# RWKV-7 chunk recurrence: steps that accumulate in PSUM on N, with M in 64 columns

### Which function is being tuned?

```python
def rwkv7_scan(r, logw, k, v, kk, a, s0):
    def step(s, inp):
        rt, wt, kt, vt, kkt, at = inp
        sa = jnp.einsum('bhij,bhj->bhi', s, -kkt)
        s = (s * jnp.exp(wt)[:, :, None, :] + sa[..., None] * (kkt * at)[:, :, None, :]
             + vt[..., None] * kt[:, :, None, :])
        y = jnp.einsum('bhij,bhj->bhi', s, rt)
        return s, y
    xs = tuple(t.transpose(1, 0, 2, 3) for t in (r, logw, k, v, kk, a))
    s_fin, y = lax.scan(step, s0, xs)
    return y.transpose(1, 0, 2, 3), s_fin
```

### What does the change do?

M is kept in 64 columns for both heads, where it was a block diagonal of 128; a step is one matmul for each head, with `start=False`, onto the place in PSUM where N was made, and VectorE then multiplies the sum by the decay. N and its decayed copy `rnw` are gone. z is no longer made beside M but in the banks of Y, and is read there after Y's copies; the keys of the next pair are summed after the second step instead of before the first, and the pieces of the first two steps come after it.

```diff
@@ -273,8 +273,7 @@
         rtq = sb("rtq", [P, 2, 2, 3, 3, C], L)
         rgh = sb("rgh", [P, 2, 3, P], L)
 
-        rmt = sb("rmt", [P, NCH, P], L)
-        rnw = sb("rnw", [P, NCH, 64], L)
+        rmt = sb("rmt", [P, NCH, 64], L)
         rz = sb("rz", [P, T], L)
         ryi = sb("ryi", [P, T], L)
         rst = sb("rst", [P, 11, 64], L)
...
@@ -707,7 +705,7 @@
             def pair(more, ahead):
 
                 def state(c):
-                    return rst[:, 9, :] if c == 8 else rnw[:, 0, :] if c == 1 else rst[:, c, :]
+                    return rst[:, 9 if c == 8 else c, :]
 
                 def square(level, h):
 
...
@@ -761,30 +759,29 @@
                     t["rw_ghs_odd" if h else "rw_ghs"].next(pe)
                     for g, (g0, n) in enumerate(GROUPS):
                         for c, q in chunk_parts(n):
-                            nc.tensor.matmul(ps[r, 2 + c, 160 * g:160 * g + 96], rgh[q, h, g, 0:64], rsb[q, 0, h, g, C:4 * C], start=True, stop=True)
+                            nc.tensor.matmul(ps[r, 2 + c, P * g:P * g + 64], rgh[q, h, g, 0:64], rsb[q, 0, h, g, C:3 * C],
+                                             start=g == 0, stop=False, skip_group_check=True)
                         for c, q in chunk_parts(n):
-                            nc.tensor.matmul(ps[r, 2 + c, 160 * g + 96:160 * g + 160], rsb[q, 0, h, g, C:3 * C], rgh[q, h, g, 64:128],
-                                             start=True, stop=False, skip_group_check=True)
+                            nc.tensor.matmul(ps[r, 2 + c, P * g + 64:P * g + P], rsb[q, 0, h, g, C:3 * C], rgh[q, h, g, 64:128],
+                                             start=False, stop=False, skip_group_check=True)
                         for c, q in chunk_parts(n):
-                            ins = nc.tensor.matmul(ps[r, 2 + c, 160 * g + 96:160 * g + 160], rsb[q, 1, h, g, C:3 * C], rtok[q, g, 2, 64 * h:64 * h + 64],
-                                                   start=False, stop=True, skip_group_check=True)
+                            ins = nc.tensor.matmul(ps[r, 2 + c, P * g + 64:P * g + P], rsb[q, 1, h, g, C:3 * C], rtok[q, g, 2, 64 * h:64 * h + 64],
+                                                   start=False, stop=False, skip_group_check=True)
                 t["rw_mn"].made(ins)
                 for h in range(2):
                     r = slice(64 * h, 64 * h + 64)
                     for g, (g0, n) in enumerate(GROUPS):
                         for c, q in chunk_parts(n):
-                            nc.tensor.matmul(ps[r, (0, 1, 6, 7)[c], C * g:C * g + C], rgh[q, h, g, 64:128], rsb[q, 0, h, g, 3 * C:4 * C],
-                                             start=True, stop=False, skip_group_check=True)
+                            nc.tensor.matmul(ps[r, (0, 1, 6, 7)[c], C * g:C * g + C], rgh[q, h, g, 0:64], rsb[q, 0, h, g, 3 * C:4 * C],
+                                             start=g == 0, stop=False, skip_group_check=True)
                         for c, q in chunk_parts(n):
-                            ins = nc.tensor.matmul(ps[r, (0, 1, 6, 7)[c], C * g:C * g + C], rtok[q, g, 2, 64 * h:64 * h + 64], rsb[q, 1, h, g, 3 * C:4 * C],
-                                                   start=False, stop=True, skip_group_check=True)
+                            nc.tensor.matmul(ps[r, (0, 1, 6, 7)[c], C * g + 96:C * g + P], rgh[q, h, g, 64:128], rsb[q, 0, h, g, 3 * C:4 * C],
+                                             start=False, stop=False, skip_group_check=True)
+                        for c, q in chunk_parts(n):
+                            ins = nc.tensor.matmul(ps[r, (0, 1, 6, 7)[c], C * g + 96:C * g + P], rtok[q, g, 2, 64 * h:64 * h + 64], rsb[q, 1, h, g, 3 * C:4 * C],
+                                                   start=False, stop=False, skip_group_check=True)
                 t["rw_yi"].made(ins)
-                t["rw_yis"].next(pe)
-                if more:
-                    rw_keys()
                 t["rw_mns"].next(pe)
-                if more:
-                    t["rw_kroot"].next(pe)
                 if ahead:
                     s7 = take()
                     s3 = take()
...
@@ -793,15 +790,28 @@
                         t["rw_state"].next(pe, 2)
                     elif c not in (8, 1):
                         t["rw_state"].next(pe)
-                    t["rw_step"].made(nc.tensor.matmul(ps[:, 2 if c == 8 else 0, 0:64], rmt[:, c, :], state(c), start=True, stop=True))
+                    for h in range(2):
+                        r = slice(64 * h, 64 * h + 64)
+                        c0 = P * (c // 4) + 64
+                        ins = nc.tensor.matmul(ps[r, 2 + c % 4, c0:c0 + 64], rmt[r, c, :], state(c)[r], start=False, stop=True, skip_group_check=True)
+                    t["rw_step"].made(ins)
+                    if c == 8:
+                        continue
+                    if c == 1:
+                        t["rw_yis"].next(pe)
+                        t["rw_zs"].next(pe)
+                        if more:
+                            rw_keys(0)
                     if ahead:
-                        k = c % 8
-                        ins = rw_piece(s7, 7, (k,))
-                        if k == 7:
-                            t["unit_used"].made(ins)
-                        ins = rw_piece(s3, 3, (k,))
-                        if k == 7:
-                            t["unit_used"].made(ins)
+                        for k in ((0, 1) if c == 1 else (c,)):
+                            ins = rw_piece(s7, 7, (k,))
+                            if k == 7:
+                                t["unit_used"].made(ins)
+                            ins = rw_piece(s3, 6, (k,))
+                            if k == 7:
+                                t["unit_used"].made(ins)
+                if more:
+                    t["rw_kroot"].next(pe)
                 t["rw_state"].next(pe)
                 for c in range(NCH):
                     for h in range(2):
...
@@ -1315,13 +1325,13 @@
                 t["rw_gh"].k += 1
                 t["rw_yi"].next(act)
                 for b, c in ((0, 0), (6, 2)):
-                    A(ryi[:, 0:256].rearrange("p (g c t) -> p c g t", g=2, c=4)[:, c:c + 2], ps[:, b:b + 2, 0:64].rearrange("p c (g t) -> p c g t", g=2), ACT.Copy)
-                t["rw_yis"].made(A(ryi[:, 256:T], ps[:, 0, 64:96], ACT.Copy))
+                    A(ryi[:, 0:256].rearrange("p (g c t) -> p c g t", g=2, c=4)[:, c:c + 2], ps[:, b:b + 2, 96:160].rearrange("p c (g t) -> p c g t", g=2), ACT.Copy)
+                t["rw_yis"].made(A(ryi[:, 256:T], ps[:, 0, 160:192], ACT.Copy))
                 if more:
-                    rw_root()
+                    rw_root(0)
                 if ahead:
                     rw_block(0, 7)
-                    rw_block(1, 3)
+                    rw_block(1, 6)
                 t["rw_final"].next(act)
                 t["rw_out"].made(A(rw_out[:, :, p, :], ps[0:64, 2, 0:256].rearrange("p (s k) -> p s k", s=2), ACT.Copy))
                 t["rw_centred"].next(act)
...
@@ -1789,27 +1799,24 @@
                     pro_mix(p + 1)
                     pro_key(p + 1)
                 t["rw_mn"].next(dve)
-                m = ps[:, 2:6, 0:480].rearrange("p c (g x) -> p g c x", g=3)
-                decay = rexp[:, 0, p, :].rearrange("p (c t) -> p c t", t=C)[:, :, C - 1:C]
-                for h in range(2):
-                    r = slice(64 * h, 64 * h + 64)
-                    tt(rmt[r, 8, r], m[r, 2, 0, 0:64], K("ident", 64 * h, 64)[r], ALU.add)
-                tt(rnw[:, 8, :], m[:, 2, 0, 96:160], decay[:, 8, :].to_broadcast([P, 64]))
-                tt(rz[:, 256:T], m[:, 2, 0, 64:96], rkeep[:, 1, 256:T], ALU.add)
-                tt(rnw[:, 0:8, :].rearrange("p (g c) v -> p g c v", g=2), m[:, 0:2, :, 96:160], decay[:, 0:8, :].rearrange("p (g c) o -> p g c o", g=2).to_broadcast([P, 2, 4, 64]))
-                for h in range(2):
-                    r = slice(64 * h, 64 * h + 64)
-                    tt(rmt[r, 0:8, r].rearrange("p (g c) v -> p g c v", g=2), m[r, 0:2, :, 0:64], K("ident", 64 * h, 64)[r].unsqueeze(1).unsqueeze(1).to_broadcast([64, 2, 4, 64]), ALU.add)
-                t["rw_mns"].made(tt(rz[:, 0:256].rearrange("p (g c t) -> p g c t", g=2, c=4), m[:, 0:2, :, 64:96],
-                                    rkeep[:, 1, 0:256].rearrange("p (g c t) -> p g c t", g=2, c=4), ALU.add))
-                t["rw_mns"].wait(dve)
-                if more:
-                    pro_floor()
+                m = ps[:, 2:6, 0:384].rearrange("p c (g x) -> p g c x", g=3)
+                decay = rexp[:, 0, p, :].rearrange("p (c t) -> p c t", t=C)[:, :, C - 1]
+                tt(rmt[:, 8, :], m[:, 2, 0, 0:64], K("ident64"), ALU.add)
+                tt(rmt[:, 0:8, :].rearrange("p (g c) v -> p g c v", g=2), m[:, 0:2, :, 0:64], K("ident64").unsqueeze(1).unsqueeze(1).to_broadcast([P, 2, 4, 64]), ALU.add)
```

(25 more changed lines are left out.)

### What does the profiler show before the change?

How to read it: one execution, slowest core, us unless ns; L and a number is a source line. 1 busy time by engine, 2 the same in 40 slices (tenths; PEclk the granted TensorE clock), 3 DMA queues, 4 the chain that set the end, 5 groups by cost and what they waited for, 6 DMA issues and landing times.

```text
span 1745.2 us, 43985 instructions
## 1 busy us (share of the span) xinstructions
PE 1645.1 (94%) x20093; PEld 1258.9 (72%) x20093; DVE 329.9 (19%) x757; ACT 238.6 (14%) x449; POOL 90.3 (5%) x113
## 2 busy tenths in 40 slices
PE   6998887877999999999998989999999999999997
PEld 4786776655777777777776778777777777777774
DVE  2435555220000011203212121000000100000002
ACT  2622111010000001112110021000001110101101
POOL 0000000530000000000000010000000000000070
PEclk9988776889999999989999968999999999999999
DMA  5321120597433444333332176999999999999994
GB/s 145 101 69 50 39 75 2 178 362 260 139 126 109 135 147 141 121 109 120 108 121 95 43 286 236 419 406 424 419 424 417 424 418 423 417 421 421 418 411 201
DMA packets 167361, 409.02 MB, mean 234 GB/s; under 512 B 9963, under 2 KB 95554, under 8 KB 167171
## 3 DMA queue, kind: packets, MB, share of 16 engines
q1 hardware_dynamic: 151398, 364.20, 54.5%
q0 software_dynamic: 10720, 35.35, 5.7%
q10 hardware_dynamic: 5180, 8.55, 1.7%
HBM read 373.12 MB, written 34.95 MB: 234 GB/s over the span
## 4 chain that ended last, share of the span: by engine, by line
PE 89%; DMA 4%; DVE 3%; issue 2%; ACT 1%; SPq 0%; DVEq 0%; ACTq 0%
PE ps L500 30%; PE ps L1063 24%; PE ps L1087 12%; PE ps L885 5%; PE ps L664 2%; DMA ring<-in_ffn_w 2%; PE ps L1092 2%; PE ps L1034 1%; DMA xring<-in_moe_w 1%; PE ps L524 1%; DMA ring<-in_ab_w_out 1%; PE ps L796 1%; PE ps L608 1%; PE ps L756 1%; PE ps L966 1%
## 5 line engine op out<-in xcount | busy, mean ns | idle before, releaser
L1063 PEld LDWEIGHTS ps<-hx,xring 128*64 128x64 f32 x11264 | 431.0, 138 | 15.1 <-issue 15.0
L500 PE MATMUL ps<-hT,ring 128*128 128x288 f32 x1664 | 423.6, 416 | 17.0 <-DMA ring<-in_ffn_w 11.2
L1063 PE MATMUL ps<-hx,xring 128*64 128x88 f32 x11264 | 434.1, 240 | 1.9 <-ACT hx_next L1448 1.0
L500 PEld LDWEIGHTS ps<-hT,ring 128*128 128x128 f32 x1664 | 322.7, 195 | 108.9 <-issue 16.8
L1087 PE MATMUL ps<-xring,gx_ 128*32 128x512 f32 x1440 | 209.4, 593 | 2.1 <-DMA xring<-in_moe_w 2.1
L1088 PE MATMUL ps<-xring,gx_ 128*32 128x512 f32 x480 | 209.2, 593 | 0.0
L1087 PEld LDWEIGHTS ps<-xring,gx_ 128*32 128x32 f32 x1440 | 57.7, 110 | 137.9 <-issue 133.2
L1506 DVE TENSOR_TENSOR gx_<-xsil,ps 128x352 f32<-128x352 f32 (+2 forms) x48 | 23.5, 491 | 369.0 <-PE ps L1063 369.0
L885 PE MATMUL ps<-gT,ring 128*128 (+1 forms) x352 | 85.6, 407 | 0.7 <-DVE gT L1506 0.7
L885 PEld LDWEIGHTS ps<-gT,ring 128*128 128x128 f32 x352 | 67.0, 190 | 19.3 <-DVE gT L1506 1.1
L500 PE MATMUL ps<-yR,ring 128*128 128x288 f32 x256 | 64.5, 415 | 6.8 <-DVE yR L1506 6.8
(11 more groups left out here) (396 smaller groups left out, 1370.7 us busy)
## 6 DMA issues: line engine op xcount, KB each, us to landing
xring<-in_moe_w SPq DMA_DIRECT2D x128, 1408.0 KB, 9.7
xring<-in_moe_w SPq DMA_DIRECT2D x48, 1536.0 KB, 11.0
ring<-in_ret_w_in SPq DMA_DIRECT2D x24, 1024.0 KB, 5.3
ring<-in_ffn_w SPq DMA_DIRECT2D x22, 1024.0 KB, 5.4
xring<-in_moe_w SPq DMA_DIRECT2D x16, 1024.0 KB, 10.6
ring<-in_ab_w_in SPq DMA_DIRECT2D x24, 512.0 KB, 3.8
y_rows<-yx POOLq DMA_DIRECT2D x33, 352.0 KB, 23.7
x_rows<-yx POOLq DMA_DIRECT2D x33, 352.0 KB, 24.5
```

The lines of the kernel that those rows point to most:

```text
L500: ins = nc.tensor.matmul(out, w[:, k, c0:c0 + m], rhs[:, k, :], start=start and k == 0, stop=stop and k == ks - 1)
L1063: ins = nc.tensor.matmul(ps[m:m + 64, bank, c0 + c * CAP:c0 + (c + 1) * CAP], w[:, x, (b0 + c) * P + m:(b0 + c) * P + m + 64], hx[:, k, :] ...
```

### How long did it take before?

| of the profiled execution | before |
|---|---|
| its own time, us | 1746.77 |
| span, us | 1745.2 |
| TensorE (PE) busy, us | 1645.1 (94%) |
| VectorE (DVE) busy, us | 329.9 (19%) |
| ScalarE (ACT) busy, us | 238.6 (14%) |
| the four pairs, first M, N product to last step, from / to about, us | 168 to 306 |
| PE L764, M and z, 96 wide, x144: busy us, mean ns | 11.2, 349 |
| PE L796, step matmuls on states, x56: busy us, mean ns | 14.9, 360 |
| DVE L1509, step's multiply and add, x32: busy us, mean ns | 9.0, 283 |
| DVE L1506, M of eight chunks, one half, x8: busy us, mean ns | 5.5, 683 |
| DVE L1506, N of eight chunks, x4: busy us, mean ns | 2.7, 681 |
| PE L664, pieces of the blocks ahead, x96: busy us, mean ns | 32.5, 475 |

### Faster or slower?

The kernel needs nearly the same time, 0.47% more.

The changed kernel took 1751.25 us (median of 15 runs, 1742.37 to 1758.95), the kernel before 1743.63 us (15 runs, 1726.55 to 1752.76). The ratio is 1.0047, 95% interval 1.0024 to 1.007: slower by half a per cent. The profiled execution of after happens to be a quick one (1742.76 us, beside 1746.77 us for that of before), so the spans of the two profiles can't be set against each other. Their stages can, with an eye on the clock: the stretch between the pairs and the first half expert, which the change doesn't touch, took 782.5 us in the profile of before and 772.9 us in that of after, with a granted TensorE clock of 0.77 and 0.90 in its last 90 us.

A forecast was written before the change was run, and what follows sets the result against it. The prediction took TensorE to bound the kernel, with only its waits in the RWKV pairs to win. Gains of 1.4 + 0.3 + 1.2 + 1.2 = 4.1 us gave 1738.5 us, range 1732 to 1745.

The forecast's parts named there:

- the prediction's first frame: Whole kernel: bound by TensorE; in the four RWKV pairs its 10.9 us of waits, with gaps, are about all that can be won.
- The strongest way to slower: Pairs with keys: chain of Y's copies, z, keys, root, floor grows over 1.5 us, clock drops more; 1749 us; slower: 0.06.
- 0.3 us was forecast: Third pair: no pieces, but VectorE waits for the square root of late keys, so only 0.3 us is gained.
- The size of the pairs' gain, 4.1 us: Four RWKV pairs: 1.4 us in the two with pieces, 0.3 in the third, 1.2 in the last, 1.2 over 14 steps.
- Steps with pieces "gain nothing else": Two pairs with pieces: steps gain nothing beyond the front's gain, since four piece instructions fill 1.19 us a step.
- the 0.7 us that was put down: Front of each pair with pieces: pieces start near 219.0 with both first steps done, instead of 219.16; 0.7 us gained.
- The 0.1 us a step that was put down: Steps without pieces: a product with one operand less and 64-row weights save some 0.1 us each.
- the 1.2 us of the sum: Steps without pieces: the saving over 14 steps, put at 1.2 us.
- The last pair's 1.2 us: Last RWKV pair: it has no keys, so 1.2 us is gained.

### Why was the prediction near for the pairs and wrong for the kernel?

**What was forecast.** 1738.5 us, range 1732 to 1745, from a sum of gains of 4.1 us in the four RWKV pairs alone; within 0.5% as the likeliest, slower only if the chain of keys and z ate the gain and TensorE's clock fell more often (1749 us). Measured: 1751.25 us beside 1743.63 us, ratio 1.0047 (1.0024 to 1.007).

**The main cause of the measured outcome** is a shift of addresses that the change brings along. A longer block of constants moves the ring of expert weights by 224 bytes, off a multiple of 256. Each row of weights then takes 5 ns longer to transfer (220 in place of 215 ns for 5632 bytes), the weights arrive at 409 GB/s instead of 417, where TensorE takes 416, and the expert stage takes 642.5 us instead of 630.7 us. The kernel before with this shift alone took 1749.45 us beside 1740.59 us, with experts of 642.1 us; the changed kernel with the ring back on a multiple of 256 took 1737.48 us, with experts of 632.8 us.

**The step that failed** is the prediction's first frame: that the kernel is bound by TensorE and that only waits in the pairs are at stake. It put the change's effect on the experts at nothing, without a reason; it was 11.8 us. With the 3.7 us that the pairs won, that makes 8.1 us more, beside 7.6 us between the two medians. The experts are bound by TensorE with about 0.3% to spare on the weights' side (417 beside 416 GB/s), and the page of before hinted at it: the share of the DMA engines was 9 tenths or more in fifteen of the 40 slices, fourteen of them at the end, in the experts. Over half of the loss, 6.4 us, fell in the one half expert in which row gathers share the DMA engines with the weights. The resized constants and buffers were in the diff, and were not asked about.

**The strongest way to slower** was named wrongly too, and that its 1749 us lies near the measured time is luck. The chain of keys, root and floor did not eat the gain. In the pairs with pieces (the 288-wide matmuls of later input projections that TensorE does behind each step) only the keys' matmul stood in TensorE's way, 1.33 us in the second pair, and root and floor passed within the pieces' time. In the third pair all of them stand in the chain of after (keys at 255.64, root, floor and inverse to 260.18), and from its first step to its last state it took 8.9 us in place of 8.0 us; yet the pair as a whole took 36.5 us in place of 38.0 us, 1.5 us less where 0.3 us was forecast. Nor was the clock lower: its median over the runs was 0.949 after and 0.947 in the 29 runs of before.

**The size of the pairs' gain, 4.1 us, came out near, in part by luck.** Its terms missed in both directions. From the first transposes to the output projection the pairs took 167.1 us before and 163.4 us after; in the two kernels that had the old recurrence at another ring address 166.0 and 166.8 us, and with the new recurrence and the aligned ring 158.9 us. The mean is 5.5 us less (166.7 beside 161.2 us), with a spread of several us, as large as the gain. Part of it goes with the granted clock: 0.62 in the last pair of after, 0.71 in that of before.

**Its terms**, one by one:
- Steps with pieces "gain nothing else": they lost. Before, step followed step in 1.19 us, after in 1.43 us. A step is now two 64-row products, four instructions with weights of 64x64, and before each group the weight path stood idle for 0.39 us behind the pieces; the kernel before shows 0.38 us where its own 64x64 weights follow pieces. Over the six steps from c = 2 to 7 that is some 1.4 us in each of the two pairs (6 x 0.24).
- The front of these pairs gained more than the 0.7 us that was put down, which made up for that. In the second pair, from the first transposes to the step of c = 2 it took 30.7 us before (193.54 to 224.23) and 26.5 us after (190.04 to 216.54). How much of it is the change's was not measured: the clock over that pair was 0.77 before and 0.88 after. The pair as a whole took 44.7 us before and 41.6 us after.
- VectorE's part of a step did not shrink with an operand less: 0.28 us with the product and addition, 0.28 us with the product alone. What shrank in a step without pieces is TensorE's part: 0.48 us of matmuls in place of 0.69 us, at the same granted clock of 0.50, 0.87 us from state to state in place of 1.07 us. The 0.1 us a step that was put down is 0.2 us at that clock. (Over 14 steps 0.1 us would also be 1.4 us, and not the 1.2 us of the sum.)
- The last pair's 1.2 us did not show: 41.0 us before, 42.7 us after at the lower clock (0.62), and 41.0 us in the new recurrence with the aligned ring, at the same clock as before (0.71). Part of what was won behind the products was spent on the added z products ahead of the steps; how much was not measured.

### What carries over to other kernels?

When a change resizes or reorders buffers, ask which DMA destinations behind them move, and keep those of a stage that lives near its transfer rate on a multiple of 256 bytes (of 64 is not enough here; 128 was not tried): here one 24-byte buffer declared earlier took 32 bytes and gave back about 11 us of 1750. Compare the rate that the bottleneck engine consumes (bytes of one turn over its time) with the rate of the queue that feeds it, and not with the rate of all transfers: 416 beside 417 GB/s looks like a TensorE-bound stage, and is a DMA-bound one as soon as the transfers slow by 2%. A lead in a ring softens a burst of other transfers: the half expert with the gathers took 2.4 us more than the others where the ring had a lead, and 8.8 us more where it had none. And when a total contradicts its stage, compare the profiles stage by stage, the untouched ones too: the loss stood 700 us behind the change.

### What did the runs show of the hardware?

- The time of transfers of 1 to 1.5 MB into SBUF depends on the address within a partition. With all rows on multiples of 256 bytes a row of 5632 bytes took 215 ns and one of 4096 bytes 159 ns; with 64 or 224 bytes left over 220 and 164 ns, in three kernels. All transfers together ran at up to 422 GB/s beside 414 to 415.
- From issue to landing, a transfer of 1408 KB took a median of 9.7 and 9.9 us with the aligned ring, 13.3 to 13.9 us with the others. That moves much more than the rate, since the transfers that wait for their turn add up while the ring's lead is eaten: in the changed kernel it rose from 10.7 to 14.9 us within the stage.
- Weights of 64x64 did not load as closely behind the 288-wide matmuls with 128x128 weights as weights of 128x128 did: 0.39 us idle on the weight path ahead of each step after, 0.38 us ahead of the first 64x64 weights before, none ahead of the 128x128 weights of the steps before, all at a granted clock of 1.00.
- On VectorE a 128x64 product with a per-partition scalar, read from PSUM, takes 0.28 us, as long as the product and addition with a second operand from SBUF.
